# Products of a core's own tokens: split fp32r with tokens stationary, or plain fp32 with weights stationary

### Which function is being tuned?

```python
def layer(h, lw, conv_hist, ssm_init, k_pre, v_pre, logf_pre, front, back):
    h, u = pre_mix(h, lw)                       # macaron half-step 1, then rmsnorm
    proj = u @ lw['w_in']
    z, xbc, dt_raw, q, kvf, g_ssm, g_attn = jnp.split(proj, [...], axis=-1)
    k, v, logf = split_kvf(kvf, lw['f_bias'])
    o_ssm, conv_state, ssm_state = ssm_branch(z, xbc, dt_raw, conv_hist, ssm_init, front, back, lw)
    ...
    o_attn = fox_attend(q, k_all, v_all, c_all[:, P:], c_all, ...)
    merged = (jax.nn.sigmoid(g_ssm) * (o_ssm @ lw['w_br_ssm'])
              + jax.nn.sigmoid(g_attn) * (o_attn.reshape(b, L, D_ATTN) @ lw['w_br_attn']))
    h = h + merged @ lw['w_out']
    h = h + 0.5 * swiglu(rmsnorm(h, lw['norm_ffn2']), lw['ffn2_w_in'], lw['ffn2_w_out'])
    return h, k, v, logf, ssm_state, conv_state
```

### What does the change do?

C, q, both gates, both branch products and `wo` no longer take split weights. Their tiles are used as they land: one tile of 1024 x 128 weights is stationary, 128 columns at a time, in plain fp32 matmuls, and the own tokens, in plain fp32 too, are what moves. Results have features on partitions, four blocks of 128 features side by side in a PSUM bank. C has one such tile for each group, straight into bank 7 behind the group's B, in place of two units of 512 columns and a transpose for each group. z and FFN 2 keep the split form. The transposes of C, q, the merged branches and the input of FFN 2 go, as do the splits of the attention and SSD outputs; the norm ahead of FFN 2 is summed by a matmul with ones, and the new stream is transposed once, for the last residual. All 24 tiles of q, ga and gs stand in the V stage (12 did), so 16 tiles of bs are left for the attention stage (28 stood there), whose heads are now scheduled in pairs with four probability buffers. Three more tile buffers open early in the V stage, the eight late ones when bs starts.

```diff
-EMPTIED_BY = {... "C": "act", ... "q": "act", "ga": "act", "gs": "act", "ba": "dve", "bs": "dve", "wo": "dve", ...}
-OWN_TILES = [(kind, c, i) for kind, c in (("q", 0), ("q", 1), ("ga", 0)) for i in range(KT * WIDE // SLOT)]
-V_AND_OWN = [tile for m in range(KT) for tile in (OWN_TILES[2 * m - 4:2 * m - 2] if m >= 2 else []) + [("V", m, 0)]]
+OWN_TILES = [(kind, m, 0) for kind in ("q", "ga", "gs") for m in range(KT)]
+V_AND_OWN = [tile for m in range(KT) for tile in (OWN_TILES[4 * m - 8:4 * m - 4] if m >= 2 else []) + [("V", m, 0)]]
...
-RING, XRING = 4, 8
+RING, YRING, ZRING, XRING = 4, 2, 1, 8
+FOURS = [range(0, 4), range(4, 8)]
+ENDING = [range(0, 4), range(4, 7), range(7, 8)]
+BLOCKS = {"C": [range(g, g + 1) for g in range(8)], "q": FOURS, "ga": FOURS, "gs": FOURS, "bs": FOURS, "ba": ENDING, "wo": ENDING}
+FILLS = [(1, 1)] * 6 + [(1, 0)] * 2
...
+            def features_unit(i, n):
+
+                u = UNITS[i]
+                kind, t = u.kind, u.tiles[n]
+                per = 2 if kind == "bs" else 1
+                w, _ = raw_of(t)
+                out = bank(7, CWIN) if kind == "C" else bank(own_bank(i), OWN, at=n // per * OWN)
+                raw_ready(pe, t)
+                if i == AT["C", 0]:
+                    pe.wait_ge(xown_ready, 1)
+                for k in range(KT):
+                    kk = n % per * KT + k
+                    if kind == "ba" and u.n == n == 0 and k % 4 == 0:
+                        pe.wait_ge(o_ready, k // 4 + 1)
+                    if kind == "wo" and u.n == n == 0:
+                        pe.wait_ge(merged, group_of("ba", k) + 1)
+                    ins = pe.matmul(out, w[:, k * P:(k + 1) * P], MOVING[kind][:, kk, :], start=kk == 0, stop=kk == per * KT - 1)
+                ins.then_inc(w_used, 1)
...
-                    turn(bank(7, CWIN), ctok[0:CWIN, g * P:g * P + P]).then_inc(c_turned, 1)
+                    features_unit(AT["C", g], 0)
...
-                elif kind == "qt":
-                    c = step[1]
-                    wait_emptied(pe, AT["q", c])
-                    for j in range(4):
-                        ins = turn(bank(6 + c, OWN, at=j * P), qtok[0:OWN, (4 * c + j) * P:(4 * c + j + 1) * P])
-                    ins.then_inc(q_turned, 1)
-                elif kind == "mt":
...
+                elif kind == "nsum":
+
+                    pe.wait_ge(h1_squared, len(ENDING))
+                    for m in range(KT):
+                        ins = pe.matmul(bank(4, 1, OWN), sq2[:, m, :], ones[:, 0:1], start=m == 0, stop=m == KT - 1)
+                    ins.then_inc(h1_summed, 1)
+                elif kind == "h1t":
+
+                    pe.wait_ge(o_ready, HALVES)
+                    wait_emptied(pe, AT["wo", len(ENDING) - 1])
+                    for m in range(KT):
+                        ins = turn(bank(6 + m // 4, P, OWN, at=m % 4 * P), hown[:, m, :])
+                    ins.then_inc(h1_turned, 1)
```

More of the change, by code:

```diff
@@ L70 @@
 PARTS = [(0, 6), (6, 6), (12, 6), (18, 4)]
-WIDE = 512
-CHUNKS2 = [(c, min(WIDE, FF - c)) for c in range(0, FF, WIDE)]
-HALVES = D // WIDE
+WIDE, ROW = P, 512
+CHUNKS2 = [(c, min(ROW, FF - c)) for c in range(0, FF, ROW)]
+HALVES = D // ROW
 YROWS = [(0, 64), (64, OWN)]
@@ L137, in add, with add_group @@
         tiles.extend((kind, n, i, nk, width) for i, nk in enumerate(nks))
+    def add_group(kind, g, rows=KT):
+        of = [(m, i) for m in BLOCKS[kind][g] for i in range(rows // KT)]
+        units.append(Unit(kind, g, range(len(tiles), len(tiles) + len(of)), (KT,) * len(of), P, EMPTIED_BY[kind]))
+        tiles.extend((kind, m, i, KT, P) for m, i in of)
     def add_both(*both):
-        per = SLOT // WIDE
+        per = SLOT // ROW
         nks = (per,) * (KT // per)
@@ L145, in add_both @@
         for u, (kind, n) in enumerate(both):
-            units.append(Unit(kind, n, [len(tiles) + at for at, (v, _) in enumerate(order) if v == u], nks, WIDE, EMPTIED_BY[kind]))
-        tiles.extend(both[u] + (i, per, WIDE) for u, i in order)
+            units.append(Unit(kind, n, [len(tiles) + at for at, (v, _) in enumerate(order) if v == u], nks, ROW, EMPTIED_BY[kind]))
+        tiles.extend(both[u] + (i, per, ROW) for u, i in order)
     for p, (f0, nt) in enumerate(PARTS):
@@ L157, in list_units @@
         add("B", g)
+        if g:
+            add("C", g)
         add("x", (g, 0))
[L159 removed]
+        if g == K1_GROUP:
             add("K", 1)
[L161 removed]
         add("z", g, width=GW)
@@ L165, in list_units @@
             add("K", 0)
-            add("C", 0, width=WIDE)
+            add("C", 0)
     for m in range(EARLY_K, KT):
         add("K", m)
[L169 to L179, removed]
+    at, base = {}, len(tiles)
+    for t, (kind, m, i) in enumerate(V_AND_OWN):
+        at.setdefault((kind, m if kind == "V" else group_of(kind, m)), []).append(base + t)
+        tiles.append((kind, m, i, KT, P))
+    for (kind, n), of in sorted(at.items(), key=lambda u: ("V", "q", "ga", "gs").index(u[0][0]) * KT + u[0][1]):
+        units.append(Unit(kind, n, of, (KT,) * len(of), P, EMPTIED_BY[kind]))
+    for kind, rows in (("bs", 2 * KT), ("ba", KT), ("wo", KT)):
+        for g in range(len(BLOCKS[kind])):
+            add_group(kind, g, rows)
     add_both(("ffa2", 0), ("ffb2", 0))
@@ L191, with place_tiles @@
 OWN_FIRST = AT["q", 0]
-LATE_FIRST = AT["ga", 1]
+LATE_FIRST = AT["bs", 0]
 TAIL = UNITS[LATE_FIRST].first
-def slot_of(t):
[L198 to L214, removed]
+SPLIT_TILES = [t for t, tile in enumerate(WTILES) if tile[0] not in BLOCKS]
+SPLIT_BELOW = [sum(s < t for s in SPLIT_TILES) for t in range(len(WTILES) + 1)]
+MORE_FROM = min(UNITS[OWN_FIRST].tiles) + 3
+def place_tiles():
+    opens = [0] * RING + [MORE_FROM] * (YRING + ZRING) + [TAIL] * XRING
+    last, uses, out = [-1] * len(opens), [0] * len(opens), []
+    for t in range(len(WTILES)):
+        freed = {s: before - (AHEAD if WTILES[before][0] not in BLOCKS else 0) if before >= 0 else s - len(opens)
+                 for s, before in enumerate(last) if opens[s] <= t}
+        s = min(freed, key=freed.get)
+        uses[s] += 1
+        out.append((s, last[s], uses[s]))
+        last[s] = t
+    return out
+PLACED = place_tiles()
+def slot_of(t):
+    return PLACED[t][0:2]
+USES = [uses for _, _, uses in PLACED]
 def count_emptied():
-    done, out = {"act": 0, "dve": 0}, []
+    done, out = {"act": 0, "dve": 0, "own": 0, "C": 0}, []
     for u in UNITS:
@@ L394, in make_schedule @@
         unit("K", m, after[m - EARLY_K])
-    in_v = {0: after[KT - EARLY_K], 4: [("qt", 0)], 6: [("qt", 1)]}
-    for kind, n, j in V_AND_OWN:
+    in_v = {0: after[KT - EARLY_K]}
+    for kind, n, _ in V_AND_OWN:
         if kind == "V":
@@ L399, in make_schedule, with fill_in @@
             continue
-        i = AT[kind, n]
+        blocks = BLOCKS[kind][group_of(kind, n)]
+        i, j = AT[kind, group_of(kind, n)], n - blocks[0]
         splits(UNITS[i].tiles[j] + 1 + AHEAD)
         steps.append(("unit", i, j))
-        if j == len(UNITS[i].nks) - 1:
+        if n == blocks[-1]:
             steps.append(("evac", i))
[L406 to L418, removed]
+    fill = [(g, j) for g in range(len(FOURS)) for j in range(len(UNITS[AT["bs", g]].nks))]
+    def fill_in(n, between=()):
+        for _ in range(n):
+            g, j = fill.pop(0)
+            u = AT["bs", g]
+            splits(UNITS[u].tiles[j] + 1 + AHEAD, 1, between)
+            between = ()
             steps.append(("unit", u, j))
@@ L421, in fill_in @@
                 steps.append(("evac", u))
[L423 to L437, removed]
+        steps.extend(between)
+    for i in range(0, HEADS, 2):
+        one, two = FILLS[i // 2]
+        steps.append(("score", i))
+        steps.extend([("vt", KT - 1)] if i == 0 else [("turn", i - 2)])
+        steps.append(("exp", i))
+        fill_in(one)
+        steps.extend([("score", i + 1), ("scale", i)])
+        if i:
             steps.append(("turn", i - 1))
-        else:
-            fill_in(filled[:1])
+        steps.append(("exp", i + 1))
+        fill_in(two, [("scale", i + 1)])
+        if i:
             give(i - 2)
[L442 to L446, removed]
+    steps.append(("turn", HEADS - 2))
+    fill_in(1)
+    steps.append(("turn", HEADS - 1))
+    fill_in(len(fill))
+    give(HEADS - 2)
+    for g in range(len(ENDING)):
+        unit("ba", g)
+    for g in range(len(ENDING)):
+        unit("wo", g, [("x2", g)])
+    both(("ffa2", 0), ("ffb2", 0), {0: [("nsum",)], 2: [("h1t",)]})
     for j in range(1, len(CHUNKS2)):
@@ L532, in build_program @@
         with ExitStack() as s:
[L533 to L537, removed]
+            gates = sb("gates", [P, 2 * KT, OWN], F32, s)
+            added = sb("added", [P, 2, MOST, OWN], F32, s)
+            mg = sb("mg", [P, KT, OWN], F32, s)
+            sq2 = sb("sq2", [P, KT, OWN], F32, s)
+            htok = sb("htok", [P, D], F32, s)
+            sqj = sb("sqj", [P, ROW], F32, s)
```

(121 more changed lines are left out.)

401 lines of the change are left out of this document (134 added, 267 removed).

### Where does the old version spend its time?

The page is one execution under the profiler, slowest core; times in us unless marked ns, Lnnn a source line. Parts: engine busy times, 40 slices in busy tenths (PEclk is TensorE's granted clock), DMA queues, the critical chain, the costliest instruction groups (busy, mean ns, idle before and its releaser), DMA issues.

```text
span 951.6 us, 17216 instructions; the slowest of 8 cores (946.6 to 951.6 us)
## 1 busy us (share of the span) xinstructions
PE 928.8 (98%) x7015; PEld 841.9 (88%) x7015; DVE 610.0 (64%) x859; ACT 478.5 (50%) x753; POOL 82.0 (9%) x98
## 2 busy tenths in 40 slices
PE   7999999999999999998999999999999999999996
PEld 7999999999999999997989999999988766556663
DVE  5654434343444433887886888886575588989986
ACT  5332222222222221666657777774434477788865
POOL 0110011100110011310101111110300000000000
PEclk8999999999999999999999999999999999999999
DMA  8332322233322411446446453342374598899994
GB/s 238 111 96 89 112 89 79 70 119 98 94 70 84 123 56 45 142 134 167 162 115 217 152 171 103 121 116 74 89 156 140 171 318 281 239 332 327 330 328 148
DMA packets 43158, 145.25 MB, mean 153 GB/s; under 512 B 5540, under 2 KB 6324, under 8 KB 43080
## 3 DMA queue, kind: packets, MB, share of 16 engines
q1 hardware_dynamic: 41348, 139.74, 47.8%
q0 software_dynamic: 1488, 4.24, 1.9%
q10 hardware_dynamic: 244, 0.17, 0.1%
HBM read 141.96 MB, written 2.17 MB: 151 GB/s over the span
## 4 chain that ended last, share of the span: by engine, by line
PE 86%; DVE 5%; DMA 4%; ACT 3%; issue 2%; SPq 0%; DVEq 0%; ACTq 0%
PE ps L1556 63%; PE ps L1585 14%; DMA rawx<-w 3%; PE ps L1534 3%; DVE wl L1297 2%; PE ps L1728 2%; ACT wh L987 2%; PE ps L1776 1%; DMA h<-x 1%; PE ps L1805 1%; PE ps L1779 1%; PE ps L1718 0%; PE ps L1737 0%; DVE rs L1327 0%; PE ps L1735 0%
## 5 line engine op out<-in xcount | busy, mean ns | idle before, releaser
L1556 PE MATMUL ps<-xh,wh 128*128 128x264 f32 (+1 forms) x1360 | 281.6, 288 | 4.0 <-DVE xl L1309 4.0
L1297 DVE TENSOR_TENSOR wl<-raw,wh 128x1024 fp32r<-128x1024 f32 (+2 forms) x189 | 231.0, 1231 | 82.9 <-ACT wh L987 81.4
L1556 PE MATMUL ps<-xh,wl 128*128 128x264 f32 (+1 forms) x1360 | 278.0, 286 | 0.0
L1556 PE MATMUL ps<-xl,wh 128*128 128x264 f32 (+1 forms) x1360 | 277.8, 286 | 0.0
L987 ACT ACTIVATE wh<-raw 128x1024 fp32r<-128x1024 f32 (+2 forms) x189 | 188.7, 1006 | 132.8 <-PE ps L1556 108.7
L1556 PEld LDWEIGHTS ps<-xh,wh 128*128 128x128 f32 (+1 forms) x1360 | 213.1, 189 | 6.5 <-DVE xl L1309 4.7
L1556 PEld LDWEIGHTS ps<-xl,wh 128*128 128x128 f32 (+1 forms) x1360 | 211.4, 188 | 0.0
L1556 PEld LDWEIGHTS ps<-xh,wl 128*128 128x128 f32 (+1 forms) x1360 | 211.1, 189 | 0.0
L1297 DVE TENSOR_TENSOR wl<-rawx,wh 128x1024 fp32r<-128x1024 f32 x72 | 86.3, 1220 | 9.1 <-ACT wh L987 8.4
L987 ACT ACTIVATE wh<-rawx 128x1024 fp32r<-128x1024 f32 x72 | 75.0, 1055 | 11.9 <-PE ps L1585 5.7
L1407 DVE SCALAR_TENSOR_TENSOR cvt<-xp,par_s,cvt 128x528 f32<-128x528 f32 (+1 forms) x96 | 63.0, 656 | 22.9 <-ACT cvt L1084 20.7
(11 more groups left out here) (261 smaller groups left out, 1200.6 us busy)
## 6 DMA issues: line engine op xcount, KB each, us to landing
raw<-w SPq DMA_DIRECT2D x157, 512.0 KB, 4.8
rawx<-w SPq DMA_DIRECT2D x72, 512.0 KB, 11.1
raw<-w SPq DMA_DIRECT2D x24, 384.0 KB, 3.1
raw<-w SPq DMA_DIRECT2D x10, 256.0 KB, 2.8
vt<-vadd SPq DMA_DIRECT2D x5, 512.0 KB, 8.5
h<-x SPq DMA_DIRECT2D x3, 528.0 KB, 8.2
kT<-kadd SPq DMA_DIRECT2D x4, 296.0 KB, 6.2
sini_s<-sini POOLq DMA_DIRECT2D x8, 128.0 KB, 4.7
```

The lines of the kernel that those rows point to most:

```text
L1297: dve.tensor_tensor(wl[:, t % SLOTS, 0:n], src, wh[:, t % SLOTS, 0:n].bitcast(F32), ALU.subtract).then_inc(rest_dve, 1)
L1556: ins = pe.matmul(bank(pair(i) + a, HALF, mrows), w[:, s, k * P:k * P + mrows], x[:, k, a * HALF:(a + 1) * HALF], start=k == 0 and w is wh ...
```

### How long did it take before?

| | us |
|---|---|
| median of 3 runs | 951.38 |
| lowest of them | 950.82 |
| profiled execution, its own time | 953.38 |
| its span, slowest core | 951.6 |
| TensorE busy | 928.8 (98%) |
| VectorE busy | 610.0 (64%) |
| ScalarE busy | 478.5 (50%) |
| TensorE's share of the chain that ended last | 86% |

### What did the forecast say?

The prediction took TensorE to bound the kernel around the change. It summed 951.4 + 21.7 (dearer tiles) - 3.5 (transposes) - 4 (short gaps) = 965.6 and predicted 965 us, range 934 to 979.

### What happened to the run time?

Change in run time: +2.1%.

The kernel after took 972.04 us (median of 4 runs; 968.57 the lowest), the kernel before 951.58: a ratio of 1.0206, with a 95% interval from 1.0171 to 1.0240. One run of each kernel (1089.86 and 1018.2 us), in the kernel after with four cores at a granted clock of 0.82 to 0.85, is left out of the ratio. On another chip, measured again without any edit, the ratio was 1.0232 (1.0215 to 1.0249). So the change makes the kernel about 20 us slower, 5 to 7 us more than forecast and inside the range. Whether that is more than 2% the first interval does not decide; the second lies above.

A forecast was written before the change was run, and what follows sets the result against it.

The forecast's parts named there:

- The step that carried the forecast: Own-token tiles on TensorE: 128-column weight loads set the pace, 1.73 us a tile, 0.34 us more, +21.7 us over 64 tiles.
- The strongest way to the other side: Own-token tiles: loads hide behind matmuls, 1.06 us a tile, 64 tiles save 21 us, about 926 us; faster by over 2%: 0.17.
- the 3.5 us of transposes: TensorE: about 32 transposes (C, q, merged, kept and new stream, less those that stay) go, at 0.11 us each, -3.5 us.
- short waits: TensorE's short gaps: freeing VectorE and ScalarE of splitting 64 tiles buys only these, -4 us.
- The step that missed: Weight transfers: seven more tile buffers help and slower own tiles ask less of them; no cost in the sum.
- the transfers near their limit only in the last 100 us: Weight transfers over the whole kernel: near their limit only in the last 100 us; no term in the sum.

### Why was the prediction right, and which terms were off?

**The main cause.** A 512 KB weight tile used for the own tokens became dearer on TensorE, the engine that sets the end. Before, six fp32r matmuls of 512 moving weight columns took 1.39 us a tile; afterwards eight plain fp32 matmuls with 128 weight columns stationary and 74 tokens moving take 1.74 to 1.79 us. In the trace they are 16 records, two for each matmul, each with its own load of the stationary columns. Over 64 tiles that is 56 x 0.39 + 8 x 0.35 = 24.6 us; the ratio is 1.0206, about 20 us, the rest being what ended waits and dropped transposes gave back, less a new wait. What sets the pace is the load of the stationary columns: with 96 in place of 128 columns stationary (and the results as much narrower) in 12 of 16 records, and nothing else altered, those records came every 84 ns in place of 111, and the whole loss was gone (ratio 0.9998, 0.9987 to 1.0008). With half the tokens moving in those 12 records, a tile of the attention stage still took 1.79 us where the clock was full. The length of the load is not all of it: with 64 columns in the 12 records they came every 88 ns, and the ratio was 1.0050.

**The step that carried the forecast.** It read, from a single pair of 128-column plain fp32 loads in the trace before (of 32 rows; two loads of 182 ns inside 0.29 us, so 108 ns apart) and from eight 74-column ones (66 ns apart), that the load and not the moving data would set the pace: 1.73 us a tile, +21.7 us in all. This held; 1.74 us was measured for C and 1.78 to 1.79 elsewhere. The term came out 3 us too small (24.6 measured), because the 108 ns were 111 in a long series.

The Trainium skill, "TensorE: Matmul & The Clock Gate", section "LDWEIGHTS (loading the stationary operand)", states that a load's time is the number of stationary columns over 1.2 in ns and does not depend on the rows; an estimate from it for 128, 96 and 74 columns is 107, 80 and 62 ns. The traces come close, with 111, 84 and 66 ns a record, and with 108 ns between loads of 32 rows and 111 between loads of 128. A load's whole duration, latency included, was 192, 165 and 136 ns for 128, 96 and 64 columns, 0.88 ns for each further column. For 64 columns the estimate is 53 ns, and there the measurement differs: 88 ns a record, or 74 if a change of width is charged by itself.

**The strongest way to the other side.** It had the 128-column loads hidden behind the matmuls, 66 ns a record, 1.06 us a tile and 926 us in all (its sum leaves out the 3.5 us of transposes). It did not happen: records came every 111 ns, and halving the tokens that moved did not shorten them.

**What came back.** The forecast took 4 us for short waits and 3.5 us for transposes, 7.5 together. 144 us of splitting and evacuating left VectorE and ScalarE. On core 3, whose clock did not fall at the start of the attention stage, the kernel became 14.5 us longer (951.6 to 966.1) at a price of 24.6, so some 10 us came back, the new waits already taken off. The term was about 3 us too small, and the tile's price 3 us too small as well; that the two cancel, and such a core comes out near the 14 us that were forecast, is luck. Waits did go: before, between 440 and 480 us, TensorE was idle for 2.8 us and its clock granted at 0.96, as a C tile waited for its split weights; afterwards it was never idle there, and the way to the first q tile was 5.7 us shorter in spite of dearer C tiles. The last product was 3.2 us shorter, but it was transfers that it had waited for and not the freed engines. The traces count 32 transposes fewer, 3.5 us at 0.11 each as forecast. The 16 one-column matmuls that the norm now takes, 1.2 us, were not in the forecast.

**The step that missed.** The forecast said that seven more tile buffers would help the transfers (it is three more than before, seven besides the eight late ones), and gave late weights no cost. In fact the first tile behind the V stage was placed in one of the eight late buffers, which open only when that stage is over, and the one queue that issues transfers in order stood still behind it: on core 3 52 GB/s over the 21 us before, the small buffers unused, and then a wait of 1.7 us of TensorE for its weights. On some cores the granted clock fell after this wait. In the first measurement it was core 1 alone (0.89 over 30 us), which ended at 970.1 us and the others at 961.8 to 966.1. In the second, on another chip, it was three cores of the four that had waited 1.6 to 1.9 us (0.83, 0.89 and 0.83); they ended at 968.6 to 971.6 us, the fourth at 966.1, and the four that had waited 0.4 to 0.6 us at 963.4 to 963.9. The time is that of the slowest core, so the kernel took 972 and not the 965 that was forecast, which is about where the cores without that fall ended.

With the first four tiles given to the small buffers the transfers ran at 151 GB/s there, and the clock was full at the start of the attention stage on all eight cores. The last core came to the products behind attention at 831.6 us, where without that edit it was 834.6 and 837.6 in the two measurements, 3 to 6 us later. The ratio was 1.0158 (1.0139 to 1.0176) in place of 1.0206 to 1.0232, 5 to 7 us less. So the traces show most of that difference up to this point; the ratios, of different chips, give its size only roughly. The forecast also had the transfers near their limit only in the last 100 us, while in the kernel before the DMA engines were already busy for 0.97 of the time between 770 and 800 us.

**What stays open.** How much of the some 10 us is waits that ended and how much is the clock that came back with them is not separated. Why a change from 128 to 64 stationary columns would cost about 0.09 us, a value solved from two runs, and one from 128 to 96 nothing visible was not tried further. With fewer stationary columns the results are narrower too, and no run separates the two.

### What carries over to other kernels?

When operands of a small product trade places, cost the load of the new stationary side first: here 128 columns of fp32 cost 111 ns a record, and 74 moving columns did not hide them. Work taken from engines that are busy but off the chain (here 144 us) buys only the waits that it ended, so count those waits and not the work. And when buffers of different opening times share one queue that issues in order, look at which buffer the first tile behind a stage is given: it can hold back all others.

### What did the runs show of the hardware that was not expected?

- TensorE busy for the whole of a 90 us stretch was granted only 0.79 of its clock when in 12 of 16 records half as many columns streamed behind the same loads, and 0.50 over 30 us later; with all 74 columns it had 1.00 in the first of these stretches. A shorter moving side cost 52 to 55 us where it was expected to cost nothing.
- Records with 64 stationary columns between ones with 128 took 88 ns on average, more than those with 96 (84 ns); with half as many changes of width, and two more narrow records a tile, a tile fell from 1.51 to 1.35 us.
- Four cores waited 1.6 to 1.9 us for the same tile of weights (2.5 to 2.7 us of idle time within 15 us). The clock fell on three of them and not on the fourth, which put 2.5 to 5.5 us between cores that do the same work.
